# Samples' mLSTM states: key by value products on 32 rows in one pass, queries in four column tiles, and the steps spread half a unit apart

**Profile.** One profiled execution on the slowest core, in us unless ns is written; L12 is line 12 of the kernel. 1 busy time (PEld: TensorE's weight loads), 2 busy tenths in 40 slices (PEclk: granted clock), 3 DMA queues, 4 the chain that ended last, 5 costly groups with the idle time before them and its releaser, 6 DMA issues.

```text
span 794.7 us, 14395 instructions
## 1 busy us (share of the span) xinstructions
PE 709.3 (89%) x5450; PEld 567.7 (71%) x5450; DVE 393.2 (49%) x870; ACT 294.5 (37%) x530; POOL 140.9 (18%) x247
## 2 busy tenths in 40 slices
PE   1999999999999999999799999985999999687880
PEld 1799999999666689999688899874565554343430
DVE  3575433466755553848677577647622222111123
ACT  5433554375633354656433445434211111101010
POOL 6000100000443400042342110000112322121110
PEclk9999999999999999999999999996999999999995
DMA  5243443321888934372898659937899999999975
GB/s 202 107 149 118 149 156 122 131 103 72 283 245 252 273 131 166 107 244 100 267 351 291 213 190 383 374 110 267 345 421 420 419 419 421 418 419 421 420 311 208
DMA packets 38185, 202.57 MB, mean 255 GB/s; under 512 B 7442, under 2 KB 7970, under 8 KB 18914
## 3 DMA queue, kind: packets, MB, share of 16 engines
q1 hardware_dynamic: 23938, 158.98, 51.8%
q0 software_dynamic: 13744, 41.32, 16.4%
q10 hardware_dynamic: 432, 1.31, 0.4%
HBM read 184.24 MB, written 23.12 MB: 261 GB/s over the span
## 4 chain that ended last, share of the span: by engine, by line
PE 63%; DMA 18%; DVE 11%; ACT 4%; issue 3%; SPq 0%; POOL 0%; DVEq 0%; ACTq 0%; POOLq 0%
PE bank L1871 23%; DMA fm<-in_w_moe 11%; PE bank L1875 10%; PE bank L2243 7%; PE bank L1861 4%; DMA em<-in_w_moe 4%; PE bank L2263 3%; PE bank L2033 2%; DVE rm L1201 2%; ACT rm L860 1%; PE bank L2215 1%; DMA out_C_sample<-fm 1%; DMA fm<-y_rows 1%; PE bank L2127 1%; PE bank L2022 1%
## 5 line engine op out<-in xcount | busy, mean ns | idle before, releaser
L1871 PE MATMUL bank<-rm 128*128 128x320 f32 x1344 | 205.7, 311 | 0.0
L1871 PEld LDWEIGHTS bank<-rm 128*128 128x128 f32 x1344 | 197.4, 188 | 4.4 <-issue 3.9
L1201 DVE TENSOR_TENSOR rm<-fm,rm 128x2048 fp32r<-128x2048 f32 x48 | 110.2, 2295 | 64.9 <-ACT rm L860 64.3
L1875 PE MATMUL bank<-rm 128*128 128x256 f32 x960 | 122.2, 286 | 0.0
L1875 PEld LDWEIGHTS bank<-rm 128*128 128x128 f32 x960 | 118.5, 194 | 1.2 <-DVE fm L1600 0.5
L2243 PE MATMUL bank<-fm,em 128*64 128x256 f32 x368 | 90.9, 392 | 16.6 <-DMA fm<-in_w_moe 11.3
L860 ACT ACTIVATE rm<-fm 128x2048 fp32r<-128x2048 f32 x48 | 92.1, 1919 | 16.5 <-PE bank L1871 10.2
L2243 PEld LDWEIGHTS bank<-fm,em 128*64 128x64 f32 x368 | 48.5, 139 | 51.7 <-issue 29.6
L2245 PE MATMUL bank<-fm,em 128*64 128x256 f32 x320 | 79.7, 394 | 0.0
L1159 ACT ACTIVATE fm<-bank 64x256 f32<-64x256 f32 x32 | 12.0, 375 | 137.7 <-PE bank L2245 137.7
L792 POOL DMA_INDIRECT y_rows<-fm,im x32 | 28.9, 903 | 166.7 <-DVE fm L1767 166.7
(11 more groups left out here) (411 smaller groups left out, 942.0 us busy)
## 6 DMA issues: line engine op xcount, KB each, us to landing
fm<-in_w_moe SPq DMA_DIRECT2D x57, 1024.0 KB
fm<-in_w_dense SPq DMA_DIRECT2D x48, 1024.0 KB, 4.9
em<-in_w_moe SPq DMA_DIRECT2D x39, 1024.0 KB
fm<-in_state_C POOLq DMA_DIRECT2D x32, 257.0 KB, 5.7
out_C_sample<-fm POOLq DMA_DIRECT2D x32, 257.0 KB, 7.0
fm<-in_cache_kT POOLq DMA_DIRECT2D x16, 512.0 KB, 7.1
fm<-in_cache_v POOLq DMA_DIRECT2D x8, 512.0 KB, 5.1
em<-in_cache_v POOLq DMA_DIRECT2D x8, 512.0 KB, 7.5
```

Source lines behind the costliest of these rows:

```text
L1201: s(TT(pair[c % 2][1], cube(raw[c % RAW1], KC), pair[c % 2][0], ALU.subtract), sem("split_done"))
L1871: ins = mm(bank[b][:, 0:NT], w[:, k, P * u:P * (u + 1)], a[:, k, :], start=first, stop=final)
L1875: ins = mm(bank[b][0:r, 0:CW], a[:, k, TILE0[u]:TILE0[u] + r], w[:, k, :], start=first, stop=final)
```

**Starting point.**

| what | before |
|---|---|
| time, median of 3 runs | 795.72 us (794.91 to 795.89) |
| span of the profiled execution | 794.7 us |
| PE busy in it | 709.3 us (89%) |
| DVE, ACT, POOL busy | 393.2, 294.5, 140.9 us |
| mean granted TensorE clock | 0.973 |
| chain that ended last | PE 63%, DMA 18%, DVE 11% |

**Reference program.**

```python
def mlstm_chunk(carry, xs):
    C, n, m = carry
    ...
    s = jnp.einsum('bhtd,bhsd->bhts', q, k) * w_intra
    num = w_inter[..., None] * jnp.einsum('bhtd,bhde->bhte', q, C) + jnp.einsum('bhts,bhse->bhte', s, v)
    den = w_inter * jnp.einsum('bhtd,bhd->bht', q, n) + jnp.sum(s, axis=-1)
    ...
    C_new = decay_state[..., None, None] * C + jnp.einsum('bhs,bhsd,bhse->bhde', w_rows, k, v)
    n_new = decay_state[..., None] * n + jnp.einsum('bhs,bhsd->bhd', w_rows, k)
```

**Modification.** The step SB is taken apart. SK, the key by value product of one sample and head, reads 32 rows of a prepared pair of tiles in the single-pass type (fp32r), with the values padded by two columns; those rows hold high and low parts of keys and values, which SP (ACT and DVE) splits once for each head, SC places by four products with 0/1 matrices, and ACT and DVE copy out of banks 3 and 4. SQ does the queries of two samples at once, as four products of 32 columns, in the four column tiles of bank 5. SE closes a head. One SK is hung behind each half of a unit and behind each unit, over all of gb and the first three chunks of fk (a unit with steps in its middle is issued as two halves of its loop); the third unit of an fk chunk has none in the middle. The scores SA move to the section mv. State buffers are eight at first, later six, loaded in pairs; the samples are taken in the order 0, 4, 1, 5, 2, 6, 3, 7. The gates of the third row tile move from fk 0 to fk 3, and the norms of fk two units later.

```diff
-NCIN, NCOUT = 4, 4
+NCOUT = 4
+PAIR_SLOT = (0, 1, 2, 3, 0, 1, 2, 3, 0, 1, 2, 0, 1, 2, 0, 1)
+PAIR_ROUND = tuple(PAIR_SLOT[:p].count(s) for p, s in enumerate(PAIR_SLOT))
...
-    after("ga", 2, 1).append(("SA", 0, 0))
-    after("ga", 3, 0).append(("F1", 1, 0))
     for h in range(HM):
-        for b in range(BS):
-            line = after("ga", 3, 1, (h * BS + b) * 9 // (HM * BS))
-            line.append(("SB", h, b))
-            if h == 0 and b in (4, 5, 6):
-                line.extend({4: (("F2H", 1, 0),), 5: (("F2L", 1, 0), ("F2H", 1, 1)), 6: (("F2L", 1, 1),)}[b])
-        if h < HM - 1:
-            line.append(("SA", h + 1, 0))
+        after("mv", h, 1).append(("SA", h, 0))
+    after("ga", 2, 1).append(("SP", 0, 0))
+    after("ga", 3, 0).extend((("F1", 1, 0), ("SC", 0, 0)))
     after("ga", 3, 1).append(("F3", 1, 0))
-    after("fk", 0, 0).append(("F1", 2, 0))
-    after("fk", 0, 1).append(("F3", 2, 0))
-    after("fk", 1, 0).append(("F2", 2, 0))
+    slots = [after("ga", 3, 1)]
+    for section, chunk in [("gb", c) for c in range(CPS)] + [("fk", c) for c in range(3)]:
+        for u in range(units_of(CPS * SECTIONS.index(section) + chunk)):
+            if u < 2:
+                slots.append(mid[CPS * SECTIONS.index(section) + chunk, u])
+            slots.append(after(section, chunk, u))
+    for n, line in enumerate(slots):
+        h, q = n // BS, n % BS
+        if q % 2 == 0:
+            line.append(("SQ", h, q // 2))
+        line.append(("SK", h, sample_of(n)))
+        if h == 0 and q in (3, 4, 5):
+            line.extend({3: (("F2H", 1, 0),), 4: (("F2L", 1, 0), ("F2H", 1, 1)), 5: (("F2L", 1, 1),)}[q])
+        if h < HM - 1 and q == 4:
+            line.append(("SP", h + 1, 0))
+        if h < HM - 1 and q == 6:
+            line.append(("SC", h + 1, 0))
+        if q == BS - 1:
+            line.append(("SE", h, 0))
+    assert len(slots) == HM * BS
+    after("fk", 3, 0).append(("F1", 2, 0))
...
+    after("fk", 3, 1).append(("F3", 2, 0))
+    after("fk", 3, 2).append(("F2", 2, 0))
     for w, section in enumerate(("fk", "fq")):
         for t in range(3):
-            after(section, 3, 2, 2 * t).append(("N1", w, t))
-            after(section, 3, 2, (4, 5, 8)[t]).append(("N2", w, t))
+            late = 2 * (1 - w)
+            after(section, 3, 2, 2 * t + late).append(("N1", w, t))
+            after(section, 3, 2, (4, 5, 8)[t] + late).append(("N2", w, t))
     after("fv", 2, 1).extend((("FS0", 0, 0), ("FR", 0, 0)))
     for n in range(HF + 2):
...
+def sample_of(n):
+    return n % BS // 2 + BS // 2 * (n % 2)
+def next_pair(p):
+    return PAIR_SLOT.index(PAIR_SLOT[p], p + 1) if PAIR_SLOT[p] in PAIR_SLOT[p + 1:] else None
...
@@ -713,19 +783,24 @@
             def state(n):
-                pool.dma_start(Cin[n % NCIN], A["state_C"][n % BS, n // BS]).then_inc(sem(f"cin_in{n % NCIN}"), 16)
-            for n in range(NCIN - 1):
+                pool.dma_start(Cin(n), A["state_C"][sample_of(n), n // BS]).then_inc(sem(f"cin_in{PAIR_SLOT[n // 2]}"), 16)
+            for n in range(3):
+                state(n)
+            pe_past(("P1", 1, HM - 1))
+            state(3)
+            pe_past(("P2", 1, HM - 1))
+            for n in range(4, 8):
                 state(n)
             pool.wait_ge(sem("cx_done"), 2 * HM)
-            state(NCIN - 1)
             out(O["C_prompt"], Cx, "stored")
             for n in range(HM * BS):
                 pool.wait_ge(sem("cout_full"), n + 1)
-                if n + NCIN < HM * BS:
-                    state(n + NCIN)
-                pool.dma_start(O["C_sample"][n % BS, n // BS], Cout[n % NCOUT]).then_inc(sem(f"cout_out{n % NCOUT}"), 16)
+                pool.dma_start(O["C_sample"][sample_of(n), n // BS], Cout[n % NCOUT]).then_inc(sem(f"cout_out{n % NCOUT}"), 16)
+                if n % 2 == 1 and next_pair(n // 2) is not None:
+                    for m in (0, 1):
+                        state(2 * next_pair(n // 2) + m)
             pool.wait_ge(sem("k_normed"), 3)
             out(O["k_prompt"], fk[:, 0:2, :], "stored")
...
@@ -986,6 +1056,11 @@
                 r = ROWS[t]
                 for i in range(2):
                     gate_hi(t, i)
+                if t == 2:
+                    act.wait_ge(sem("hv_full"), 6)
+                    act.dma_start(gk, A["k_norm_g"].partition_broadcast(P)).then_inc(sem("rows_in"), 16)
+                    act.dma_start(gq, A["q_norm_g"].partition_broadcast(P)).then_inc(sem("rows_in"), 16)
...
+            def SP(st):
                 h = st[1]
-                n = 2 * HM + h
-                pe_past(("P2", 1, HM - 2 + h) if h < 2 else ("SB", h - 2, BS - 1))
+                pe_past(("P1", 1, HM - 1) if h == 0 else ("SC", h - 1, 0))
                 act.wait_ge(sem("low_added"), n_low(first("mv") + h + 1))
-                s(A_(vx2[NS:2 * NS, h, :], vx2[0:NS, h, :], ACT.Copy))
-                for k in range(2):
-                    s(A_(kw[n % 2][NS * k:NS * (k + 1), 0:P], kM(2, h)[:, P * k:P * (k + 1)], ACT.Copy,
-                         scale=ew[0:NS, 2, 8 + h:9 + h]), sem("kw_ready") if k else None)
-                keys_of_step(h * BS)
-            def keys_of_step(n):
-                if n >= 2:
-                    pe_past(("SB", (n - 2) // BS, (n - 2) % BS))
-                s(A_(kwm[n % 2][:, 0:P], kw[n // BS % 2][:, 0:P], ACT.Copy, scale=blk8[:, n % BS:n % BS + 1]),
-                  sem("kwm_ready"))
-            def SB(st):
-                _, h, b = st
-                if b < BS - 1:
-                    keys_of_step(h * BS + b + 1)
-                else:
-                    got(st, 5)
-                    act.wait_ge(sem("inter_used"), HM + h)
-                    s(A_(inter[0:NS, :], bank[5][NS:2 * NS, 0:DE], ACT.Copy), sem("inter_upper"))
+                s(A_(k_parts[0:NS, :], kM(2, h), ACT.Copy, scale=ew[0:NS, 2, 8 + h:9 + h]))
+                s(A_(v_parts[0:NS, :], vx(2, h, DM), ACT.Copy), sem("kw_ready"))
+            def SC(st):
+                h = st[1]
+                got(st, 3)
+                if h == 1:
+                    act.wait_ge(sem("stored"), 16 * 5)
+                done(A_(k_rows[h], cube(bank[3][:, 0:2 * DM], 2), ACT.Copy), 3)
+            def SE(st):
+                h = st[1]
+                got(st, 5)
+                act.wait_ge(sem("inter_used"), HM + h)
+                s(A_(inter[0:NS, :], bank[5][NS:2 * NS, 0:DE], ACT.Copy), sem("inter_upper"))
             def N1(st):
                 _, w, t = st
...
+                if w == t == 0:
+                    for i in range(NCOUT):
+                        act.wait_ge(sem(f"cout_out{i}"), 16 * (HM * BS // NCOUT))
                 for i, b in enumerate((6, 7)):
                     got(st, b)
                     ins = A_((fkT, fqT)[w][:, 4 * i:4 * i + 4, TILE0[t]:TILE0[t] + r],
...
                 h = st[1]
                 got(st, 3)
-                n = 2 * HM + h
-                pe_past(("P2", 1, HM - 2 + h) if h < 2 else ("SB", h - 2, BS - 1))
-                done(TT(SW[n % 2][0:NS, 0:64], bank[3][0:NS, 0:64], W[2][0:NS, h, 0:64], ALU.mult), 3)
                 if h == 0:
-                    s(v.memset(qm, 0.0))
-                    lay_queries(h)
+                    dve.wait_ge(sem("gate_acts"), 3)
+                    dve.wait_ge(sem("consts"), 3)
+                    s(CP(pick_r, pick))
+                    s(v.tensor_reduce(low_sum, lows, AX_X, ALU.add))
+                    s(TSC(v_one[:, 1:2], low_sum, 0.0, None, ALU.mult))
+                    s(TSC(v_one[:, 0:1], low_sum, -1.0, 1.0, ALU.mult, ALU.add))
+                done(TT(W_two[0:NS, h, 0:64], bank[3][0:NS, 0:64], W_two[0:NS, h, 0:64], ALU.mult), 3)
             def lay_queries(h):
                 for k in range(2):
                     s(CP(diag(qm[:, 576 * k:576 * (k + 1)]), qT[:, 2 * h + k, TP:NT].rearrange("p (b t) -> p b t", t=TS)),
                       sem("qm_full"))
-            def SB(st):
+            def SP(st):
+                h = st[1]
+                dve.wait_ge(sem("kw_ready"), 2 * HM + h + 1)
+                s(STT(k_parts[NS:2 * NS, :], kM(2, h), ew[0:NS, 2, 8 + h:9 + h], k_parts[0:NS, :], ALU.mult, ALU.subtract))
+                s(TT(v_parts[NS:2 * NS, :], vx(2, h, DM), v_parts[0:NS, :], ALU.subtract), sem("parts_split"))
+                if h == 0:
+                    s(v.memset(qm, 0.0))
+                    lay_queries(h)
+            def SC(st):
+                h = st[1]
+                got(st, 4)
+                if h == 1:
+                    dve.wait_ge(sem("stored"), 16 * 5)
+                s(CP(v_rows[h][:, :, DM:DV], v_one.unsqueeze(1).broadcast_to([P, 2, 2])))
+                done(CP(v_rows[h][:, :, 0:DM], cube(bank[4][:, 0:2 * DM], 2)), 4)
+            def SK(st):
                 _, h, b = st
-                n = h * BS + b
+                n = h * BS + 2 * (b % (BS // 2)) + b // (BS // 2)
                 if n >= NCOUT:
                     dve.wait_ge(sem(f"cout_out{n % NCOUT}"), 16 * (n // NCOUT))
```

(167 more changed lines are left out.)

8 lines of the change are left out of this document (1 added, 7 removed).

**Forecast.** TensorE's own work was taken to bound the stretch from 198.1 to 316.2 us: 67 us dense, 27 us step products and 6 us waits make 100 in place of 118, a gain of 18 us, so 777 us (767 to 790).

**Effect.** The edit hardly moved the run time (+0.46%).

| what | before | after |
|---|---|---|
| time, median of 20 runs each | 796.34 us (794.16 to 802.38) | 800.86 us (794.35 to 805.23) |
| ratio to before | | 1.0046, 95% interval 1.0031 to 1.0062 |
| span of the profiled execution | 794.7 us | 801.0 us |
| PE, DVE, ACT busy | 709.3, 393.2, 294.5 us | 705.1, 400.7, 282.8 us |
| mean granted TensorE clock | 0.973 | 0.958 |

The change made the kernel slower, by 0.46%: little, but the interval is clear of 1, and 777 us had been forecast. Among the 20 runs of the changed kernel the time follows the granted clock: the three at 0.967 took 794.35, 796.85 and 797.59 us, the three at 0.955 took 801.83, 803.41 and 805.23 us.

The account below looks back on a forecast made before the run.

Parts of the forecast that it names:

- TensorE's own work sets this stretch: Between 198.1 and 316.2 us, TensorE, busy nearly throughout at full clock, sets the length, 118.1 us.
- The products of the 32 steps fall from 39 to about 22 us: In the state steps, keys fall from 20.5 to 8 us and queries from 18.6 to 14 us.
- 12 us of the steps were waits that would shrink to 6: Of the steps' 51 us, 12 were TensorE-VectorE waits and bank handovers; half units between steps leave 6 us.
- Half units cost nothing: In gb and fk, dense units keep about 67 us in the sum; no cost is given for halving them.
- The work behind the state steps moves as a whole: Behind the stretch nothing takes back the 18 us; the DMA-limited experts' stretch (share 0.89) moves as a whole.
- DMA makes a floor near 90 us: In the changed stretch, DMA has 73 + 13 = 86 us of work, a floor near 90 us.
- VectorE holding an addition behind a weight split, 1 us in each of 32 steps, 800 us: In fk chunks, a split or late state delays VectorE's addition; TensorE loses about 1 us per step; slower: chance 0.08.
- other small products: Between 198.1 and 316.2 us, small products take about 2 us of the dense units' 67 us.

**Why the prediction was wrong.**

The forecast was 777 us, 18 us gained; the time was 800.86, 4.5 us lost (ratio 1.0046, 1.0031 to 1.0062). The main cause of the loss: the forecast took TensorE's full clock for granted. With the changed schedule TensorE stood still behind VectorE, and the chip granted it half its clock, 1.2 in place of 2.4 GHz, for 20.2 us of the 153 us between the last unit of section ga and section fv, where the kernel before had full clock. With products that nobody reads put into seven of those waits, and the order of the work left as it was, the clock there was full and the kernel took 792.46 us against 801.31 us of the changed kernel beside it: 8.9 us, the whole loss and 4 us of gain. The clock does not explain the whole miss, though: at full clock too the gain was 4.1 us and not 18, and the step that failed there is the one on the waits, below. The Trainium skill ("TensorE: Matmul & The Clock Gate", section "HAM oscillation — how this bites in real kernels") tells of the same thing in a loop whose products stand still for data; this trace agrees, with 0.50 granted from 229.3 us behind a stop of 3.74 us. The clock also fell behind a stop of 2.09 us.

Step by step:

- *TensorE's own work sets this stretch.* Right before the change (busy for 106.75 of 110.54 us of the state stretch), not after it: with the waits filled it was busy for 96.55 of 98.19 us, but 7.0 of these went to products that nobody reads, put where it waited for VectorE.
- *The products of the 32 steps fall from 39 to about 22 us.* Right in the sum by luck, as two errors cancel. Keys take 0.42 us a step, 13.4 us and not 8: the rate of dense products (0.12 us each) was taken for two products on 32 rows between dense ones. Queries of two samples take 0.58 us in four column tiles, what one sample took in two, 9.3 us and not 14. Together 22.7 us.
- *12 us of the steps were waits that would shrink to 6.* This step failed before the clock comes into it. TensorE was idle for only 4.5 of the 152.6 us before the change, 3.8 of them among the steps. The rest of the 12 us was work: other small products (4.6 us, where 2 had been allowed), and keys stretched by the bank handover (up to 0.93 us from start to start, where 0.64 had been taken for all). After the change TensorE was idle for 11.4 us of the same work: 7 us more, where 6 us less had been forecast.
- *Half units cost nothing.* Not said, but assumed. Twelve products of 320 columns with a step before and behind take 1.96 us from start to start (213.15 to 215.11), 1.86 as half of an unbroken unit of 3.72 us; of 256 columns 1.62 us, against 1.44. With 16 and 12 such halves that is about 1.6 + 2.2 = 3.8 us. The Trainium skill ("TensorEngine Tiling (Array Packing)", section "Key Properties") says that a change of tiling mode drains the engine; each step here changes from 128 to 32 rows and back, and the trace agrees in direction. No run separates this part, so its cause is not shown.
- *The work behind the state steps moves as a whole.* Right for the part from fv to the end: 444.35 us before, 444.49 us with full clock in the changed stretch (446.82 and 444.4 us in two traces of the changed kernel, a difference that stays unexplained). But the forecast took the rest of fk and fq for that part too, and they became longer: even with the filled waits 47.6 us in place of 42.0, since the third row tile's gates now lie there and TensorE waited for them (16 products of filling, 2.0 us, and 0.2 us more), for a weight split (1.6 us) and for fk's norms (0.8 us).
- *DMA makes a floor near 90 us.* Not reached: the DMA share was 0.78 in the 103.3 us of the state stretch, and no wait of TensorE there was put down to a state's arrival.
- *On the other side stood VectorE holding an addition behind a weight split, 1 us in each of 32 steps, 800 us.* The mechanism was the right one, the shape wrong: 6 us in five waits, the longest 3.74 us, and then the clock. In that wait the addition stood in VectorE's order behind a key split and a weight split (a subtraction of 2.29 us), which both waited for ScalarE. Moving the key split half a unit later (and the third row tile's gates one unit) gave 799.60 us and left 2.74 us of that wait, with the weight split still ahead; cutting 28 of the 32 steps' additions to a quarter of their columns (0.28 us in place of 0.48) left 3.1 us of it, with 797.25 us. A kernel with the addition ahead of the weight split was not run, so that this order makes the wait is read from the timelines and not shown by a run.

The sum with the measured terms, at full clock: the state stretch gains 12.3 us (110.5 to 98.2), 2.6 us are lost ahead of it, where the scores and the first placing now lie, and 5.6 us behind it: 4.1 us, as measured (796.60 to 792.46). The clock then takes 8.9 us; in two traces of the changed kernel the stretch itself is 7.6 and 8.1 us longer than with the waits filled. That the spreading were the fault was tried as well: with the steps bunched as before the change the kernel took 809.50 us, with 16.2 us of idle TensorE and a clock of 0.88 over the same work.

What stays open is what sets a spell's length. The wait of 3.74 us was followed by 3.3 us at half clock (6.6 in a second trace of the same kernel), the 2.74 us that were left of it with the key split moved by 13.3 us, and one of 0.67 us at 278 us by a spell of 10 us, in both traces of the changed kernel. The same wait (0.66 and 0.67 us) had full clock behind it in the traces with the key split moved and with the additions cut, so it does not make that spell by itself. The runs show that filled waits end the spells, not which property of the waits and of the work between them sets their length.

**What to carry to other kernels.**

Before a gain on TensorE is counted, see who must take its results at the new pace: here, with one pair of banks, an addition that stood behind another stage in VectorE's order stopped TensorE for up to 3.74 us, and the stop was paid twice where the clock fell behind it. Count as idle only what the busy column shows as idle; what is left when products are subtracted from a stretch is not yet a wait. When a change moves the time the wrong way, compare the granted clock of the same work in both traces first, and test it by filling the waits with products that nobody reads.

**What the runs showed of the hardware.**

- After the clock had fallen, TensorE ran on at half clock although it was busy: 10.20 of 10.20 us busy at 0.50 from 280.6 us. TensorE was idle for 11.4 us in the changed stretch; with seven of its waits filled the kernel was 8.9 us faster, although TensorE had 66 products more to do.
- The same kernel spread over 794.35 to 805.23 us in 20 runs, with the clock between 0.967 and 0.955 and the longer times at the lower clock. The kernel before spread nearly as far, 794.16 to 802.38 us in 20 runs and 794.06 to 804.15 in 13 others, there with the clock at 0.967 to 0.973, so the clock is not all that moves the time.
- Two single-pass products on 32 rows of 258 columns cost 0.42 us between dense work, 0.21 us each, against 0.12 us for dense ones of 256 columns on 128 rows. Their weight loads take about as long: 181 ns for 32 rows, 188 ns for 128 (medians). The Trainium skill ("TensorE: Matmul & The Clock Gate", section "LDWEIGHTS (loading the stationary operand)") says that such a load's time goes by columns and not by rows, and the trace agrees.
- Four column tiles of 32 columns took their four fp32 products in 0.58 us, the time of two products in two tiles of 64.
